# A two-layer hybrid encoder: squares five tiles ahead, late gates, and gating-stage stores issued by SyncE

**Profile.** The page is one execution under the profiler, slowest core; times in us unless marked ns, Lnnn a source line. Parts: engine busy times, 40 slices in busy tenths (PEclk is TensorE's granted clock), DMA queues, the critical chain, the costliest instruction groups (busy, mean ns, idle before and its releaser), DMA issues.

```text
span 3102.5 us, 50976 instructions; the slowest of 8 cores (3063.2 to 3102.5 us)
## 1 busy us (share of the span) xinstructions
PE 2840.2 (92%) x17384; PEld 1589.9 (51%) x17384; DVE 1285.9 (41%) x2737; ACT 1095.4 (35%) x1949; POOL 703.5 (23%) x1049
## 2 busy tenths in 40 slices
PE   3565899999989999899999999899999999899998
PEld 1222355555544454444477786355555444344876
DVE  1112155566542586221244554035555266222333
ACT  1222355555543332343321112255554332343011
POOL 1211111111133244221112122321212324221122
PEclk9777999999999999999999999999999999899999
DMA  5531535444553215555565553655654515765454
GB/s 134 98 79 55 98 86 106 103 100 114 119 119 104 58 69 106 142 122 130 143 158 169 176 155 113 82 110 133 139 140 113 128 50 114 158 150 151 141 170 129
DMA packets 337721, 369.60 MB, mean 119 GB/s; under 512 B 75456, under 2 KB 280768, under 8 KB 335168
## 3 DMA queue, kind: packets, MB, share of 16 engines
q0 software_dynamic: 147504, 200.48, 29.0%
q1 hardware_dynamic: 189968, 165.86, 19.4%
HBM read 311.13 MB, written 127.77 MB: 141 GB/s over the span
## 4 chain that ended last, share of the span: by engine, by line
PE 77%; DMA 12%; DVE 4%; ACT 3%; issue 3%; POOL 1%; DVEq 0%; ACTq 0%; POOLq 0%; SPq 0%
PE ps L537 36%; PE ps L1376 9%; PE ps L1139 8%; PE ps L634 6%; PE ps L1364 4%; PE ps L1388 4%; PE ps L888 4%; DMA s_d<-ost 3%; PE ps L912 2%; DMA v_d<-ost 2%; PE ps L879 2%; DMA a_d<-ost 2%; DVE xn L593 1%; DMA g_d<-ost 1%; DMA o16n<-o_d 1%
## 5 line engine op out<-in xcount | busy, mean ns | idle before, releaser
L537 PE MATMUL ps<-hT,ring 128*128 128x512 bf16 x5888 | 1386.7, 383 | 14.8 <-ACT zt L1051 9.2
L537 PEld LDWEIGHTS ps<-hT,ring 128*128 128x128 bf16 x5888 | 578.5, 99 | 643.3 <-issue 53.5
L757 ACT ACTIVATE et<-ps 128x512 bf16<-128x512 f32 (+2 forms) x600 | 320.9, 535 | 340.7 <-PE ps L879 192.0
L634 PE MATMUL ps<-ring,hT 128*128 128x512 bf16 x768 | 226.2, 465 | 116.5 <-DVE hT L606 92.3
L1376 PE MATMUL ps<-at,wpa 128*128 128x256 bf16 x2560 | 294.2, 273 | 4.3 <-DMA at<-a_d 4.3
L1139 PE MATMUL ps<-ring,hT 128*128 128x512 bf16 x1280 | 291.9, 379 | 0.1
L1376 PEld LDWEIGHTS ps<-at,wpa 128*128 128x128 bf16 x2560 | 251.1, 98 | 34.7 <-issue 4.8
L1109 DVE TENSOR_TENSOR ost<-ub,zt 128x512 bf16<-128x512 bf16 x160 | 68.1, 425 | 367.7 <-ACT zt L1051 310.4
L634 PEld LDWEIGHTS ps<-ring,hT 128*128 128x128 bf16 x768 | 86.0, 115 | 247.9 <-issue 196.4
L1293 ACT ACTIVATE junk<-ps 128x1024 bf16<-128x1024 f32 x40 | 40.9, 1023 | 456.1 <-PE ps L1388 456.1
L802 DVE TENSOR_TENSOR pt<-et,mk 128x512 bf16<-128x512 bf16 (+2 forms) x336 | 130.6, 395 | 164.4 <-ACT et L757 162.4
(11 more groups left out here) (107 smaller groups left out, 3293.9 us busy)
## 6 DMA issues: line engine op xcount, KB each, us to landing
ring<-w_in POOLq DMA_DIRECT2D x36, 1024.0 KB, 10.2
x<-x SPq DMA_DIRECT2D x56, 512.0 KB, 4.3
g_d<-ost POOLq DMA_DIRECT2D x160, 128.0 KB, 2.1
s_d<-ost POOLq DMA_DIRECT2D x160, 128.0 KB, 2.1
a_d<-ost POOLq DMA_DIRECT2D x160, 128.0 KB, 3.0
gt<-g_d SPq DMA_DIRECT2D x160, 128.0 KB, 3.8
at<-a_d SPq DMA_DIRECT2D x20, 1024.0 KB, 8.4
v<-v_d SPq DMA_DIRECT2D x16, 1040.0 KB, 10.5
```

The source lines that it names most:

```text
L537: i = pe.matmul(acc, lhsT=k.ring[q.w.slot][:, kc, q.col:q.col + 128], rhs=hT[:, kc, t0:t0 + 512], start=(kc == 0), stop=(kc == 7))
L634: i = pe.matmul(k.ps[:, q.bank, :], lhsT=hT[:, kc, t0:t0 + 128], rhs=k.ring[q.w.slot][:, kc, :], start=(kc == 0), stop=(kc == 7))
L757: act.activation(out=k.et[u.n % 4][:, 0:u.width], in_=k.ps[:, u.bank, 0:u.width], func=AF.Exp, scale=SCALE).then_inc(s["exp_done"], 1)
```

**Timings so far.**

| | before |
|---|---|
| median of the runs | 3103.45 us (3102.55 to 3176.79) |
| profiled execution, its own time | 3104.05 us |
| its span, slowest core (core 1) | 3102.5 us |
| spans of all cores | 3063.2 to 3102.5 us |
| granted TensorE clock, core 1, mean | 0.965 |
| busy: TensorE, VectorE, ScalarE, GpSimd | 2840.2, 1285.9, 1095.4, 703.5 us |
| chain that ended last, by engine | PE 77%, DMA 12%, DVE 4%, ACT 3%, issue 3% |

**Reference program.**

```python
D_MODEL, BATCH, SEQ, DEPTH = 1024, 4, 4096, 2
def hybrid_layer(x, ...):
    h = rms_norm(x, g_pre)
    proj = h @ w_in                                   # 1024 -> 12288 columns
    u_a, v_a, z_a, q_b, k_b, v_b, z_b, gate_a, gate_b = split(proj)
    # A: gMLP gating over chunks of 128 positions, 16 channel groups
    y_a = spatial_gating(gelu(u_a), gelu(v_a), ln_g, ln_b, w_s, b_s) * silu(z_a)
    # B: 8 heads, windows (128,1), (512,4), (2048,16), mixed by softmax denominators
    y_b = mixture_of_dilations(q_b, k_b, v_b) * silu(z_b)
    m = sigmoid(gate_a + b_a) * (y_a @ w_pa) + sigmoid(gate_b + b_b) * (y_b @ w_pb)
    return x + rms_norm(m @ w_o, g_post)

def spatial_gating(u, v, ...):
    v = layer_norm(v)                                 # over 2048 channels
    s[g] = w_s[g] @ v_chunk[g] + b_s[g]               # 128 x 128 mixing in each chunk
    return u * s
```

**Patch.**

1. First stage of layer 0: ScalarE computes the squares of the rows five tiles ahead of the evictions instead of three. Three small parameter loads are issued behind the sixth x load, and the instruction that halves the gate bias moves to the stage's end.
2. Passage from layer 0 to layer 1: the norms of the last two tiles move from the output stage's end into layer 1's first stage, the turns from j = 6 to j = 7. `gpre3` no longer lies over the staging buffers, and GpSimd no longer waits for the last norm. To make room `t2` has one buffer instead of two.
3. Gating stage: gates with c >= 12 come behind all `vv` groups, with the last group's spatial products strewn among them; their weights sit in a fifth ring buffer.
4. Stores of the gating stage are issued by SyncE and have semaphores `ost_hw*`, apart from GpSimd's `ost_out*`. SyncE's loads of `s` stand in the same order of events.
5. Heads: `o16` is read back in three parts instead of two.

```diff
-              ("GA0", 2), ("GA1", 0), ("GB0", 1), ("GB1", 3), ("VV0", 0), ("VV1", 1), ("VV2", 2), ("VV3", 3),
+              ("GA0", 2), ("GA1", 0), ("GB0", 1), ("GB1", 4), ("VV0", 0), ("VV1", 1), ("VV2", 2), ("VV3", 3),
...
+    def store(self, queue):
+
+        v = self.tick("ost_full")
+        name = f"{queue}{(v - 1) % NOST}"
+        self.stores.append((name, self.tick(name, 16)))
+        return v
...
-            if j == 6:
+            if j == 7:
                 turn(nT - 2)
                 turn(nT - 1)
             v_groups(j)
+            if j < 2:
+                ev.append(("norm", nT - 2 + j))
...
+    late = [q for q in gates if q.c >= 12]
     for q in gates:
-        place(q, (5, 6, 7, 0))
+        if q.c < 12:
+            place(q, (5, 6, 7, 0))
...
+    for i, q in enumerate(late):
+        place(q, (0, 1, 2, 3))
+        while todo and 16 - len(todo) < (i - 4) * 16 // (len(late) - 5):
+            spatial(*todo.pop(0))
     for c in range(0, 16, 2):
         for kind in ("u", "za"):
...
-                    while todo and 16 - len(todo) < (i - 5) * 16 // 12:
-                        spatial(*todo.pop(0))
...
+def staging_free(eng, k, o):
+
+    if o >= NOST:
+        eng.wait_ge(k.s[k.led.stores[o - NOST][0]], k.led.stores[o - NOST][1])
...
+            if j == 5:
                 for dst, src in ((k.bgt, k.bgt_d), (k.lng, k.lng_d), (k.lnb, k.lnb_d)):
...
-            for j in range(3):
+            for j in range(5):
                 squares(j)
...
-            if li == 0 and q.c == 1 and q.t + 3 < nT:
-                squares(q.t + 3)
+            if li == 0 and q.c == 1 and q.t + 5 < nT:
+                squares(q.t + 5)
...
-            pool.wait_ge(s["xn_done"], xn0)
...
-    split = sum(sizes[:len(sizes) - 2])
+    cuts = (0, 6, sum(sizes[:len(sizes) - 2]), nTF)
...
+        def load_s(c):
             stores_until(sp, k, spatials[c - 16].ost)
             if c >= 2:
                 sp.wait_ge(s["us_done"], us0 + nB * (c - 1))
             sp.dma_start(out=k.st[c % 2][:, 0:ntF], in_=s_d[c]).then_inc(s[f"s_in{c % 2}"], 16)
+
+        for e in ev:
+            q = e[1]
+            if e[0] == "spatial" or e[0] == "group" and q.kind in ("g", "za"):
+                o = q.ost
+                dst = (s_d if e[0] == "spatial" else g_d if q.kind == "g" else a_d)[q.c][:, q.t * 512:(q.t + 1) * 512]
+                sp.wait_ge(s["ost_full"], o + 1)
+                sp.dma_start(out=dst, in_=k.ost[o % NOST][:, 0:512]).then_inc(s[k.led.stores[o][0]], 16)
+            if e[0] == "group" and q.kind == "g" and q is gate_ends[-1]:
+                load_s(0)
+                load_s(1)
+            if e[0] == "chunk" and e[1] == "za" and e[2] + 2 < 16:
+                load_s(e[2] + 2)
...
-            if e[0] == "spatial" or e[0] == "group" and q.kind in ("g", "za"):
-                o = q.ost
-                dst = (s_d if e[0] == "spatial" else g_d if q.kind == "g" else a_d)[q.c][:, q.t * 512:(q.t + 1) * 512]
-                pool.wait_ge(s["ost_full"], o + 1)
-                pool.dma_start(out=dst, in_=k.ost[o % NOST][:, 0:512]).then_inc(s[f"ost_out{o % NOST}"], 16)
...
-    k.gpre3 = at("gpre3", [128, D], F32, O_OST)
+    k.gpre3 = at("gpre3", [128, D], F32, O_G + 94208)
```

More of the change, by code:

```diff
@@ L28 @@
 TB = 256
-BASE = 16896
+BASE = 16576
 O_HT, O_HX, O_RING, O_OST = 0, 49152, 65536, 98304
@@ L111, in __init__ @@
         self.guard = [None] * 8
-        self.slot = [None] * 4
+        self.slot = [None] * 5
         self.w = {}
+        self.stores = []
     def tick(self, name, by=1):
@@ L167, in v_groups @@
             q.full = led.tick(f"full{q.bank}")
-            q.done = led.tick("ost_full")
+            q.done = led.store("ost_out")
             q.ost = q.done - 1
@@ L232, in finish @@
             else:
-                v = led.tick("ost_full")
+                v = led.store("ost_out")
                 q.ost = v - 1
@@ L369, in place @@
             q.before = tz.get(q.ring)
-            v = led.tick("ost_full")
+            v = led.store("ost_hw")
             q.ost = v - 1
@@ L497, in plan_output @@
         turn(2 * nb - 3)
-        ev.append(("norm", 2 * nb - 2))
-        ev.append(("norm", 2 * nb - 1))
     return ev
@@ L520, in stores_until @@
 def stores_until(eng, k, upto):
[L522 to L525, removed]
+    for o in range(max(0, upto - NOST + 1), upto + 1):
+        eng.wait_ge(k.s[k.led.stores[o][0]], k.led.stores[o][1])
+def staging_free(eng, k, o):
+    if o >= NOST:
+        eng.wait_ge(k.s[k.led.stores[o - NOST][0]], k.led.stores[o - NOST][1])
 def rows(k, j, n=128):
@@ L539, in project, with squares_of_rows, normalise_rows @@
     return i
+def squares_of_rows(act, k, t):
+    s = k.s
+    act.wait_ge(s["add_done"], t + 1)
+    act.wait_ge(s["sq3_done"], (t // 2) * 2 + 2)
+    act.wait_ge(s["sq_done"], 32 + t)
+    act.activation(out=k.junk3[:], in_=k.x3[t % 3][:], func=AF.Square, accum_out=k.ss1[:, t:t + 1]).then_inc(s["sq_done"], 1)
+    act.activation(out=k.rt1[:, t:t + 1], in_=k.ss1[:, t:t + 1], func=AF.Sqrt, bias=EPS, scale=1.0 / D)._wait_ge(
+        s["sq_done"], 32 + t + 1).then_inc(s["rt_done"], 1)
+def normalise_rows(dve, k, t):
+    s = k.s
+    dve.reciprocal(out=k.rs1[:, t:t + 1], in_=k.rt1[:, t:t + 1])._wait_ge(s["rt_done"], 32 + t + 1).then_inc(s["rn_done"], 1)
+    if t == 0:
+        dve.wait_ge(s["gpre_in"], 32)
+    dve.scalar_tensor_tensor(out=k.xn3[t % 2][:], in0=k.x3[t % 3][:], scalar=k.rs1[:, t:t + 1], in1=k.gpre3[:], op0=ALU.mult,
+                             op1=ALU.mult)._wait_ge(s["rn_done"], 32 + t + 1).then_inc(s["xn_done"], 1)
 def first_stage(nc, k, li, l, ntW, ntF, ev, led0, x_src):
@@ L572, in act_program @@
         if li == 0:
-            for j in range(3):
+            for j in range(5):
                 squares(j)
         for kind, q in ev:
+            if kind == "norm":
+                squares_of_rows(act, k, q)
             if kind != "group":
@@ L579, in act_program @@
             act.wait_ge(s["ones_done"], 2 * NOST * (li + 1))
-            if o >= NOST:
-                act.wait_ge(s[f"ost_out{o % NOST}"], 16 * (o // NOST))
+            staging_free(act, k, o)
             act.activation(out=k.ost[o % NOST][:, 0:520].rearrange("p (h e) -> p h e", e=260)[:, :, 2:258],
@@ L596, in dve_program @@
         if li == 0:
-            dve.wait_ge(s["small_in"], 48)
-            dve.tensor_scalar(out=k.bgh[:], in0=k.bgt[:], scalar1=0.5, scalar2=None, op0=ALU.mult).then_inc(s["bgh_done"], 1)
             dve.wait_ge(s["gpre_in"], 16)
@@ L602, in dve_program @@
         for kind, t in ev:
+            if kind == "norm":
+                normalise_rows(dve, k, t)
             if kind != "turn":
@@ L610, in dve_program @@
                 normalise(t.g + 3)
+        if li == 0:
+            dve.wait_ge(s["small_in"], 48)
+            dve.tensor_scalar(out=k.bgh[:], in0=k.bgt[:], scalar1=0.5, scalar2=None, op0=ALU.mult).then_inc(s["bgh_done"], 1)
     def pe_program():
@@ L615, in pe_program @@
         for kind, q in ev:
+            if kind == "norm":
+                continue
             if kind == "turn":
@@ L658, in pool_program @@
             pool.dma_start(out=v_d[q.c * 2:q.c * 2 + 2, q.t * 128:(q.t + 1) * 128, :].rearrange("h p e -> p h e"),
-                           in_=k.ost[o % NOST][:, 0:520].rearrange("p (h e) -> p h e", e=260)).then_inc(
-                s[f"ost_out{o % NOST}"], 16)
+                           in_=k.ost[o % NOST][:, 0:520].rearrange("p (h e) -> p h e", e=260)).then_inc(s[k.led.stores[o][0]], 16)
             n += 1
@@ L717, in load_o16 @@
         def load_o16(h, part):
-            done = [u for u in info["near_last"][h - 1] if (u.i0 < split) == (part == 0)][-1]
+            done = [u for u in info["near_last"][h - 1] if cuts[part] <= u.i0 < cuts[part + 1]][-1]
             if part == 0:
@@ L723, in load_o16 @@
             sp.wait_ge(s["oadd_done"], done.odone)
-            lo, hi = (0, split) if part == 0 else (split, nTF)
+            lo, hi = cuts[part], cuts[part + 1]
             sp.dma_start(out=k.o16n[:, lo:hi, :], in_=o16_d[h % 2][lo * 128:hi * 128, :].rearrange("(i p) e -> p i e", p=128)).then_inc(
@@ L740, in sp_program @@
                 load_o16(h + 1, 0)
+                load_o16(h + 1, 1)
             if h % 2 == 0 and h + 2 < HEADS:
@@ L746, in sp_program @@
             if h + 1 < HEADS:
-                load_o16(h + 1, 1)
+                load_o16(h + 1, 2)
     def act_program():
@@ L811, in dve_program @@
                     o = q.ost
-                    dve.wait_ge(s[f"ost_out{o % NOST}"], 16 * (o // NOST))
+                    staging_free(dve, k, o)
                     dve.tensor_scalar(out=k.ost[o % NOST][:, 0:512], in0=k.tz[q.ring][:], scalar1=1.0, scalar2=0.5, op0=ALU.add,
@@ L832, in dve_program @@
                 else:
-                    part = 0 if i0 < split else 1
+                    part = sum(1 for c in cuts[1:3] if i0 >= c)
```

(39 more changed lines are left out.)

2 lines of the change are left out of this document (removed).

**Effect.** The kernel now needs 3.7% less time.

The kernel after takes 2988.37 us (median of 4 runs, 2985.24 to 2993.29). Its ratio to the kernel before is 0.9632, 95% interval [0.9604, 0.9660]: 114 us less than 3103.45 us. The profiled execution took 2985.24 us, its span on the slowest core (core 2) is 2983.6 us.

What follows compares the result with a forecast made beforehand. TensorE was taken to bound nearly all of the kernel, busy 2840 of 3102 us. The terms summed as 3103 - 150 - 21 - 8 - 8 + 26 = 2942 us; predicted 2940, 8 times in 10 between 2900 and 2990.

Steps and rivals of the forecast that it cites:

- The main cause: Layer 0's first stage: a ring through normalise, copy, eviction and squares holds tiles at 10 us; squares five ahead open it.
- The first term: Layer 0's first stage: 32 tiles, each 4.8 us shorter, save about 150 us.
- the allowance of 4.9 us a tile: Layer 0's first stage: about 4.1 us of TensorE work, raised to 4.9 for stores, x loads and weights.
- The 117 idle us: Layer 0's first stage: 117 of TensorE's 262 idle us, which a reordering can win, were said to lie there.
- Late gates: Gating stages: 24 projections (16 in layer 1) to hide behind, stores not queued behind weight loads; 21 us back.
- The passage to layer 1 and the heads: Layer 1's evictions released from the last norms: 8 us; o16 load in three parts in the heads: perhaps 8.
- The loss: Output stages: loads start only behind the last gating store on SyncE; 13 us idle per layer, 26 in all.
- all five terms: Whole kernel: savings of 150, 21, 8 and 8 us, against 26 us of added idle.
- the likeliest case: Whole kernel: a time of 2940 us, from a sum of 2942 us.

**Why the prediction was partly right.**

**The main cause was right and is shown.** The forecast said that layer 0's first stage, 10 us a tile, was held by a ring: ScalarE computes the squares of tile g+3 behind the eviction of tile g, VectorE normalises tile g+3 ahead of its copy of tile g+1, and TensorE can't begin tile g+1 without that copy. The trace of the kernel before shows one turn of that ring (core 1: start, length, what): the matmuls of a tile, its second eviction, the squares and the square root, VectorE's reciprocal, normalisation and copy, and the next tile's matmuls, 9.76 us after the first.

```profile
228.62 5.30 PE L634 MATMUL ps<-ring,hT 128*128 128x512 bf16 x16 [4.02 <-DVE hT L606]
...
233.95 0.60 ACT L582 ACTIVATE ost<-ps 128x512 bf16<-128x512 f32 x1 [2.27 <-PE ps L634]
234.44 1.05 ACT L567 ACTIVATE junk<-x 128x1024 bf16<-128x1024 f32 x1
...
235.68 0.20 ACT L569 ACTIVATE rt<-ss 128x1 f32<-128x1 f32 x1
235.98 0.16 DVE L591 RECIPROCAL rs<-rt 128x1 f32<-128x1 f32 x1 [7.62 <-ACT rt L569]
236.25 1.28 DVE L593 SCALAR_TENSOR_TENSOR xn<-x,rs,gpre 128x1024 bf16<-128x1024 f32 x1
237.45 0.68 DVE L606 COPY hT<-ps 128x1024 bf16<-128x1024 bf16 x1
...
238.38 1.87 PE L634 MATMUL ps<-ring,hT 128*128 128x512 bf16 x4 [4.02 <-DVE hT L606]
```

Squares five ahead do not cut the ring, they lengthen it: the squares of tile g+3 then stand behind the eviction of tile g-2, so one turn covers three tiles instead of one, an estimated 3.3 us a tile from the 9.76, and no longer sets the pace. With those two lines alone in the kernel before, it took 2970.26 us, ratio 0.9558 [0.9501, 0.9615]; with squares three ahead again in the kernel after it took 3120.78 us, ratio 1.0048 [1.0030, 1.0066]. The stage ended at 343.7 us before, at 217.1 after, and at 345.2 with squares three ahead put back. That is the cause of the measured gain; the rest of the change is worth 9 to 20 us of loss.

**The first term was too large: 150 us, where the stage gave 127 (129 on the mean of the eight cores).** The step that failed is the allowance of 4.9 us a tile, with stores, x loads and weights in it; measured were 6.0, from TensorE's first v matmul at 26.0 us to its last at 217.1. (10 less 4.9 is 5.1 and not the 4.8 that the sum took; with 5.1 the term would have been 163 us and further off. The 117 idle us that the forecast gave to this stage are those before one line's matmuls, in both layers; TensorE idled 149 us in this stage.) Packed into less time, the v stores took a median of 8.9 us to land for 3.6 before, and in 34 places an eviction waited for its staging buffer. What the allowance underpriced most is the loads of the heads' first weights, H0 and H1, in the middle of this stage. Between 75 and 125 us of the kernel after, the DMA queues were (packets, MB, time as a share of 16 engines):

```profile
q0 software_dynamic: 6780, 3.11, 79.0%
q1 hardware_dynamic: 753, 2.72, 23.9%
```

The first line is GpSimd's queue with the weights and the v stores, the second SyncE's with x. Nearly all of the first line's packets belong to the weights, pieces of 256 KB that write 1024 rows of 256 bytes. By the packet records of the trace these 6144 packets took 79 ns each on average and 60% of all the time of the 16 engines from 75 to 125 us, for 1.6 MB; the 665 packets of x, 4096 bytes each, took 284 ns and 24% for 2.7 MB. The Trainium skill, "DMA: Bandwidth & Descriptors", section "Specifications", says that a transfer needs at least 512 bytes to reach line rate. The trace agrees in kind: a byte of the weights cost 4.4 times as much of the engines' time as one of x. With these loads moved to the end of the stage, its last matmul came at 198.4 us on the slowest core, near the 194 us that a saving of 150 had meant; with their six pieces strewn, one every two tiles, it came at 221.6. So it counts that the weights run beside the stage, and not in which order; that the smallness of their packets is the reason is read from the packet times. No run changed their size, and the weights are also cast from F32 to BF16 as they are loaded, which x is not.

**Late gates were sized right.** The forecast took 21 us back from gates strewn with the last spatial products and from stores that no longer stand behind weight loads. On the mean of the eight cores the two gating stages, without the wait at their end, took 678.3 us before and 671.1 after in layer 0, and 466.0 and 454.4 in layer 1: 18.8 us less, of which 15.1 are idle time of TensorE. Which of the two parts did it was not tried apart.

**The passage to layer 1 and the heads gave next to nothing.** The forecast took 8 us from releasing layer 1's first evictions from the last norms and 8 from reading `o16` in three parts. Between the two slowest cores layer 1's first stage shows 5.2 us and layer 0's heads 6.3, but on the mean of the eight cores it is 1.8 and 3.0 us, and the kernel before with the squares alone, which has neither edit, shows 2.3 and 2.3. So no gain of either edit can be seen, and both steps failed, though no run had one of them alone. In layer 1's first stage TensorE still waits 6.46 us for an eviction that waits for v stores to leave the staging buffers.

**The loss was seen, and was too small in the sum: 26 us, where it was 36 to 40.** The forecast said that SyncE, which now issues each gating store in its turn, starts the output stage's first loads only behind the last store. TensorE then waited 17.35 us for `yb` and 7.49 for `at` in layer 0, and 8.77 and 6.62 in layer 1; before, 1.75 and 2.57 in all. That is 36 us more. The step that failed is the one that put only a wait for `at` into the sum, 13 us a layer: `yb` stands behind the last store and a broadcast of 512 KB, and was late as well. On top of it, in layer 0, the granted clock stood at 0.50 and 0.65 across the passage and 0.93 in the 20 us behind it, where before it had stayed at 1.00. The 0.50 is the lower of the clock's two levels, 1.2 GHz; TensorE had been idle before it. On the mean of the eight cores, the waits at the end of the gating stages and the longer output stages cost 40.2 us. With the same loads issued early, on the same queue and with the stores left on SyncE, the kernel took 2968.98 us, ratio 0.9546 [0.9471, 0.9622], and the gating and output stages took 34 us less on the mean of the eight cores. The squares alone took 2970.26 us, so with the loads early the other parts no longer lose, and win little.

Put together, on the mean of the eight cores: the terms of the forecast add up to 161 us, and 112 came. The first stage is 21 us of the difference, the passages and output stages 14, the passage to layer 1 and the heads 11, the late gates 2. The time, 2988 us, lies 48 us above the likeliest case and 2 us under the upper end of the range of 2900 to 2990 us; two of its four runs, 2991.44 and 2993.29 us, lie above it. The range was laid too low: all five terms missed to the same side.

**What to carry to other kernels.**

When an engine runs at 60% and another engine's short instruction precedes each of its steps, look for a ring through the in-order programs: how many tiles ahead a helper runs decides how many tiles one turn of it covers. A stage that gets faster asks for its transfers in less time, so price them from a stretch where the DMA engines are already full, and count packets as well as bytes. Look at all cores before a few microseconds of one stage are put down to an edit. And when stores move to a queue that also prefetches for the next stage, the prefetches inherit the stores' place in the order of work: put them explicitly ahead of the last stores.

**What the runs showed that had not been expected.**

- The DMA engines can be full at 124 GB/s: with the weights' packets of 256 bytes in flight their share was 1.01 to 1.07 at 124 to 143 GB/s, and in the passage to the output stage they moved 263 GB/s at a share of 1.10.
- A SyncE instruction that issues a load can itself take long: in the kernel after, the chain of waits shows 8.18 us for one issue of a g load and 3.45 us for one of a yb load, while the loads ahead of it were in flight.

```profile
1434.39 3.45 SPq L1299
1437.84 0.05 issue
1437.95 8.18 SPq L1306
1446.13 0.04 issue
1446.17 0.70 SPq L1306
```

  So queued loads delay not only each other's landing but the issue of everything behind them, the load of `at` in this case.
- Two queues at once did not get more than the 16 engines: from 75 to 125 us GpSimd's queue took 79.0% of their time and SyncE's 23.9%, all of it together, and over the whole stage an x load took a median of 10.0 us to land for 4.2 before. No run here had all on one queue. The Trainium skill, "DMA: Bandwidth & Descriptors", section "Rules for kernel authors", says that spreading transfers over issuing engines brings no bandwidth because they share the same 16 DMA engines; this trace agrees with the shares just given.
